# Router and norm work moved under the projections, gathers by expert pair, in a two-layer hybrid MoE kernel

### What does this kernel compute?

```python
# D_MODEL 2048, SEQ 256, 16 experts of width 512, top 2, one router shared by the layers
for l in range(2):
    ...
    h_lat = rms_norm(x, norm_mix[l]) * (1 + sc1) + sh1
    y_lat = even_mixer(...) if l == 0 else fourier_mixer(h_lat, fourier_w_out[0])
    x = x + gt1 * y_lat                       # output projection, 2048x2048
    tokens = rms_norm(x, norm_ffn[l]) * (1 + sc2) + sh2
    f = moe_ffn(tokens, router_w, router_b, exp_w_gate[l], exp_w_up[l], exp_w_down[l])
    x = x + gt2 * f

def fourier_mixer(h, w_out):                  # 8 channel groups of 256
    f = fftn(h.reshape(b, t, 8, 256), axes=(1, 3), norm='ortho').real
    return f.reshape(b, t, D_MODEL) @ w_out

def moe_ffn(h, ...):
    s = sigmoid(h @ router_w)                 # s + router_b picks group and two experts
    gates = ...                               # chosen s, normalised over the two
    for e in range(16):
        out += gates[:, e:e+1] * ((silu(h @ w_gate[e]) * (h @ w_up[e])) @ w_down[e])
```

### What does the change do?

- The ring has 14 slots instead of 12 (the fallback's own ring 2 instead of 4).
- While a projection computes tile j, TensorE also transposes tile j-1 of the new `x` and adds its product with the router matrix times the norm's gain; ScalarE squares the tile and copies the transposed rows to `htok`, VectorE adds the squares. Two small products give the sums per token. The router's product with the shift is formed once for both layers (`sbias`).
- A mixture starts with a reciprocal, the scores, and the choice; ScalarE scales the token rows by 1/rms. Gain and shift are applied where the gathered columns leave PSUM, half by ScalarE, half by VectorE. Gathers are per pair of experts, and the one-hot matrix of the first pair is made ahead of the rest.
- The Fourier stage transposes the raw `x` at once; 1/rms goes into the DFT matrix over positions, gain into the evacuation, the shift into the column of frequency zero.
- The last head pair's record goes out by SyncE's queue instead of GpSimd's.

```diff
-SLOTS = 12
+SLOTS = 14
...
+    def record_out(eng, hp, rec_sem, tri_sem):
+
+        for dr in range(2):
+            if dr:
+                eng.wait_ge(t_evac, hp * 3 + 1)
+                eng.dma_start(d["rec"][bass.ds(hp, 1)][0, :, 0:DIR_LEN], rec[:, 0:DIR_LEN]
...
+            record_out(sp, HP - 1, b.rec_last, b.tri_last)
...
-            record_out(HP - 1)
...
-            sp.wait_ge(b.tri_stored, 256 * HP)
+            sp.wait_ge(b.tri_stored, 256 * (HP - 1))
+            sp.wait_ge(b.tri_last, 256)
...
+def project(pe, b, p_o, o_evac, first=0, after=lambda j: None):
...
+        after(j)
...
+            def after(j):
+                if j == 2:
+                    pe.wait_ge(rg_ready, 1)
+                    pe.matmul(p_m[:, 2 * 96:2 * 96 + LAYERS * E], b.ones[:], rsum[:], start=True, stop=True
+                              ).then_inc(sb_ready, 1)
+                    turned.pe(pe, 0)
+                turned.pe(pe, j - 1)
+
+            project(pe, b, p_o, o_evac, first=2, after=after)
+            turned.pe(pe, KT - 1)
+            pe.wait_ge(sb_out, 1)
+            turned.pe_sums(pe)
...
+            dve.wait_ge(router_in, 32)
+            own.wait()
+            by_expert = lambda ap: ap.rearrange("p (k o) -> p k o", o=1).broadcast_to([P, KT, E])
+            for l in range(LAYERS):
+                own.inc(dve.tensor_tensor(b.rg[:, l], b.router[:], by_expert(mcol[:, l, 4 * KT:5 * KT]), ALU.mult))
+                link(dve.tensor_tensor(rs[:], b.router[:], by_expert(mcol[:, l, 3 * KT:4 * KT]), ALU.mult))
+                link(dve.tensor_reduce(rsum[:, l * E:(l + 1) * E], rs[:].rearrange("p k e -> p e k"), AX.X, ALU.add))
+            dve.sem_inc(rg_ready, 1)
             dve.wait_ge(x_in, 16)
             base = ring.uses
             for t in range(KT):
+                turned.dve(dve, t - 1)
                 dve.wait_ge(ring.used, base + t + 1)
                 dve.scalar_tensor_tensor(x[:, t, :], p_o[:, t % 2, 0:T], mcol[:, 0, 2 * KT + t:2 * KT + t + 1],
                                          x[:, t, :], ALU.mult, ALU.add).then_inc(o_evac, 1)
+                if t == 4:
+                    dve.wait_ge(sb_ready, 1)
+                    dve.tensor_copy(b.sbias[:].rearrange("p l e -> p (l e)"), p_m[:, 2 * 96:2 * 96 + LAYERS * E]
+                                    ).then_inc(sb_out, 1)
+            turned.dve_logits(dve)
...
     def act(self, act):
-        x, h = self.b.x, self.hT
-        for q in range(4):
-            act.activation(h[:, 4 * q:4 * q + 4, :], x[:, 4 * q:4 * q + 4, :], ACT.Square).then_inc(self.squared, 1)
+        for t in range(KT):
+            act.wait_ge(self.made, t + 1)
+            wait(act, self.added, t - 2)
+            act.activation(self.sq[:, t % 2, :] if t else self.acc[:], self.b.x[:, t, :], ACT.Square
+                           ).then_inc(self.squared, 1)
+            if t:
+                self.act_flip(act, t - 1)
+        self.act_flip(act, KT - 1)
         act.wait_ge(self.summed, 1)
-        act.activation(self.b.rms[:], self.p_sum, ACT.Sqrt, scale=1.0 / D, bias=self.b.eps[:, 0:1]
-                       ).then_inc(self.rooted, 1)
-        for k in range(0, KT, 2):
-            act.wait_ge(self.scaled, k // 4 + 1)
-            act.activation(h[:, k, :], h[:, k, :], ACT.Identity, bias=self.shift[:, k:k + 1],
-                           scale=self.gain[:, k:k + 1]).then_inc(self.done_act, 1)
-
...
+        act.activation(self.b.rstd[:], self.p_sum, ACT.Sqrt, scale=1.0 / D, bias=self.b.eps[:, 0:1])
+
+    def act_flip(self, act, t):
+        act.wait_ge(self.flipped, t + 1)
+        act.activation(self.b.htok[:, :, t * P:(t + 1) * P],
+                       self.p_flip[:, t % 2, 0:T].rearrange("p (a c) -> p a c", a=2), ACT.Copy
+                       ).then_inc(self.flip_out, 1)
+
+    def dve(self, dve, t):
+        if 0 < t < KT - 1:
+            dve.wait_ge(self.squared, t + 1)
+            wait(dve, self.added, t - 1)
+            dve.tensor_tensor(self.acc[:], self.acc[:], self.sq[:, t % 2, :], ALU.add).then_inc(self.added, 1)
+
+    def pe(self, pe, t):
+        b = self.b
+        pe.wait_ge(self.made, t + 1)
+        wait(pe, self.flip_out, t - 1)
+        for tt in range(2):
+            mm = pe.transpose(self.p_flip[:, t % 2, tt * P:(tt + 1) * P], b.x[:, t, tt * P:(tt + 1) * P], b.ident[:])
+        mm.then_inc(self.flipped, 1)
+        for tt in range(2):
+            mm = pe.matmul(self.p_log[:, tt, 0:E], b.x[:, t, tt * P:(tt + 1) * P], b.rg[:, self.l, t, :],
+                           start=t == 0, stop=t == KT - 1)
+        if t == KT - 1:
+            mm.then_inc(self.logits, 1)
+
+    def pe_sums(self, pe):
+        pe.wait_ge(self.added, KT - 2)
+        pe.wait_ge(self.squared, KT)
+        for tt in range(2):
+            for last, part in enumerate((self.acc[:], self.sq[:, (KT - 1) % 2, :])):
+                mm = pe.matmul(self.p_sum[:, tt:tt + 1], part[:, tt * P:(tt + 1) * P], self.b.ones[:, 0:1],
+                               start=not last, stop=bool(last))
         mm.then_inc(self.summed, 1)
 
...
+    def dve_logits(self, dve):
+        dve.wait_ge(self.logits, 1)
+        dve.tensor_copy(self.b.logit[:], self.p_log[:, :, 0:E])
...
-        quad = j // 4 + 1
-        if j % 4 == 0 and quad < QUADS:
-            return [("gather", quad, 0, 5)]
-        if j % 4 == 2 and quad < QUADS:
-            return [("gather", quad, 5, 9)]
+        if j % 2 == 0 and j // 2 + 1 < PAIRS:
+            return [("gather", j // 2 + 1)]
         if j % 2 == 1 and j >= 3:
-            return [("combine", (j - 3) // 2, 0, 8)]
+            return [("combine", (j - 3) // 2)]
...
-            norm.pe_sum(pe)
-
-            for k in range(KT):
-                norm.ready(pe, k)
-                mm = pe.matmul(p_x[0:E, 1, 0:T], b.router[:, k, :], hT[:, k, :], start=k == 0, stop=k == KT - 1)
-            mm.then_inc(logits, 1)
-            pe.wait_ge(scored, 1)
-            for tt in range(2):
-                mm = pe.matmul(p_t[:, 1, tt * E:(tt + 1) * E], sT[:, tt * P:(tt + 1) * P], b.ident[0:E, 0:E],
-                               start=True, stop=True)
-            mm.then_inc(score_turned, 1)
-            norm.pe_flip(pe)
-
             pe.wait_ge(chosen_ready, 1)
             pe.matmul(p_t[:, 0, 0:E], b.before[:], chosen[:, 0, :], start=True, stop=True)
             pe.matmul(p_t[:, 0, E:2 * E], b.before[:], chosen[:, 1, :], start=True, stop=False)
             pe.matmul(p_t[:, 0, E:2 * E], b.ones[:], chosen[:, 0, :], start=False, stop=True).then_inc(counted, 1)
-            pe.wait_ge(hot_ready, 1)
+            pe.wait_ge(hot_first, 1)
             pe.wait_ge(act_clear, 1)
-            norm.flips_out(pe)
-
-            def gather(quad, r0, r1):
-
-
+
+            def gather(pair):
+
+                if pair:
+                    pe.wait_ge(hot_ready, 1)
                 wait(pe, c_evac, 8 * combined[0])
-                wait(pe, g_evac, 9 * quad + r0)
-                for r in range(r0, r1):
-                    if r >= r0 + 2:
-                        pe.wait_ge(g_evac, 9 * quad + r - 1)
-                    if r < 8:
-                        for j in range(2):
-                            k = 2 * r + j
+                wait(pe, g_act, 3 * pair)
+                wait(pe, g_dve, 2 * pair)
+                for r in range(ROUNDS):
+                    if r in (2, 4):
+                        pe.wait_ge(g_act, 3 * pair + r // 2)
+                    if r == 3:
+                        pe.wait_ge(g_dve, 2 * pair + 1)
+                    if r < 4:
+                        pe.wait_ge(token_scaled, 2 * (r // 2) + 2)
+                        for j in range(4):
+                            k = 4 * r + j
                             for tt in range(2):
-                                mm = pe.matmul(p_x[:, r % 2, j * 4 * CAP:(j + 1) * 4 * CAP],
-                                               htok[:, tt, k * P:(k + 1) * P], hot[:, tt, 4 * quad:4 * quad + 4, :],
+                                mm = pe.matmul(p_x[:, r % 2, j * 2 * CAP:(j + 1) * 2 * CAP],
+                                               htok[:, tt, k * P:(k + 1) * P], hot[:, tt, 2 * pair:2 * pair + 2, :],
                                                start=tt == 0, stop=tt == 1)
                     else:
-                        pe.wait_ge(hotq_ready, quad + 1)
-                        for pair in range(2):
-                            for tt in range(2):
-                                mm = pe.matmul(p_x[:, 0, (pair * 2 + tt) * P:(pair * 2 + tt + 1) * P],
-                                               hotq[:, tt, 2 * pair:2 * pair + 2, :], b.ident[:], start=True, stop=True)
+                        pe.wait_ge(hotq_ready, pair + 1)
+                        for tt in range(2):
+                            mm = pe.matmul(p_x[:, 0, tt * P:(tt + 1) * P], hotq[:, tt], b.ident[:],
+                                           start=True, stop=True)
                     mm.then_inc(g_ready, 1)
```

(171 more changed lines are left out.)

125 lines of the change are left out of this document (49 added, 76 removed).

### Where does the old version spend its time?

One profiled execution on the slowest core, in us unless ns is written; L12 is line 12 of the kernel. 1 busy time (PEld: TensorE's weight loads), 2 busy tenths in 40 slices (PEclk: granted clock), 3 DMA queues, 4 the chain that ended last, 5 costly groups with the idle time before them and its releaser, 6 DMA issues. The chain is left out here.

```text
span 2549.1 us, 30560 instructions
## 1 busy us (share of the span) xinstructions
PE 2231.4 (88%) x12134; PEld 1182.9 (46%) x12134; DVE 838.0 (33%) x1698; ACT 438.1 (17%) x797; POOL 233.1 (9%) x445
## 2 busy tenths in 40 slices
PE   5599999889869887676979999998789899999986
PEld 1144444334434545565854444433478654444333
DVE  2013444678747963234020111111230201111112
ACT  2122222222211133330021011100120210111000
POOL 1101333322220001220000000000000000000000
PEclk9699999999879998778989999999999899999999
DMA  9778999988467963618417999999814269999995
GB/s 348 300 278 344 365 357 368 371 342 322 148 233 293 405 251 134 250 19 323 149 66 290 421 421 420 421 422 421 360 34 150 82 251 422 420 421 421 421 421 222
DMA packets 129704, 771.73 MB, mean 303 GB/s; under 512 B 33072, under 2 KB 39200, under 8 KB 43056
## 3 DMA queue, kind: packets, MB, share of 16 engines
q1 hardware_dynamic: 101584, 721.23, 69.9%
q0 software_dynamic: 9328, 39.09, 4.3%
q10 hardware_dynamic: 18672, 9.72, 1.5%
HBM read 727.18 MB, written 42.80 MB: 302 GB/s over the span
## 5 line engine op out<-in xcount | busy, mean ns | idle before, releaser
L1900 PE MATMUL p_gu<-ring,hg 128*64 128x512 f32 x2048 | 452.7, 597 | 27.3 <-DMA ring<-in_experts 25.9
L487 PE MATMUL p_in<-arena 128*128 128x512 f32 (+1 forms) x896 | 352.5, 541 | 9.4 <-DVE rkv L783 6.6
L1900 PEld LDWEIGHTS p_gu<-ring,hg 128*64 128x64 f32 x2048 | 147.6, 138 | 309.9 <-issue 307.6
L487 PEld LDWEIGHTS p_in<-arena 128*128 128x128 f32 x896 | 167.0, 193 | 203.3 <-issue 190.2
L1921 PE MATMUL p_d<-ring,uT 128*64 128x512 f32 x1024 | 228.2, 595 | 4.4 <-DMA ring<-in_experts 2.1
L454 PE MATMUL p_mod<-arena,scol 128*32 128x512 f32 x1216 | 172.1, 651 | 52.5 <-DMA arena<-in_mod_w 28.4
L2089 DVE TENSOR_TENSOR act_g<-act_g,p_gu 64x512 f32<-64x512 f32 x32 | 22.1, 692 | 529.5 <-ACT act_g L1992 529.5
L1921 PEld LDWEIGHTS p_d<-ring,uT 128*64 128x64 f32 x1024 | 71.4, 137 | 144.5 <-issue 130.8
L1936 PE MATMUL p_x<-comb,mixT 128*128 128x256 f32 x512 | 127.6, 392 | 12.1 <-DVE x L2076 5.8
L2084 DVE COPY mixT<-p_d 64x1024 f32<-64x1024 f32 x32 | 39.3, 1227 | 268.1 <-PE p_d L1921 268.1
L1878 PE MATMUL p_x<-mixT,htok 128*128 128x256 f32 x512 | 117.5, 390 | 5.8 <-DVE mixT L2066 5.8
(11 more groups left out here) (325 smaller groups left out, 2170.3 us busy)
## 6 DMA issues: line engine op xcount, KB each, us to landing
ring<-in_experts SPq DMA_DIRECT2D x384, 1024.0 KB, 19.6
arena<-in_mod_w SPq DMA_DIRECT2D x192, 1024.0 KB, 8.0
arena<-in_w_in SPq DMA_DIRECT2D x38, 1024.0 KB, 7.5
scratch_rec<-rec POOLq DMA_DIRECT2D x8, 2180.0 KB, 13.7
ring<-in_w_out SPq DMA_DIRECT2D x16, 1024.0 KB, 19.9
ring<-in_f_out SPq DMA_DIRECT2D x16, 1024.0 KB, 19.6
arena<-scratch_rec SPq DMA_DIRECT2D x4, 3592.0 KB, 13.4
rec_rc<-scratch_rec SPq DMA_DIRECT2D x4, 3592.0 KB, 17.2
```

What stands on the lines that cost most here:

```text
L487: mm = pe.matmul(p_in[:, bank, 0:cols.stop - cols.start], wring[:, slot, k * P:(k + 1) * P], hT[:, k, cols], start=k == 0, stop=k == KT - 1)
L1900: mm = pe.matmul(p_gu[side * C:side * C + C, j % 2, :], hg[:, (j // 4) % 2, k, (j % 4) * CAP:(j % 4 + 1) * CAP], w[side][:, kk * NB:(kk + ...
```

### What were the times without the change?

| what | value |
|---|---|
| time, median of 3 | 2549.72 us (2545.1 to 2550.05) |
| profiled execution, its span | 2550.74 us, 2549.1 us |
| TensorE busy | 2231.4 us, 88% |
| VectorE, ScalarE, GpSimd busy | 33%, 17%, 9% |
| read from HBM | 727.18 MB |
| expert weights | 384 transfers of 1 MB |
| granted clock over the run | 0.939 |

### Faster or slower?

New time over old: 0.971, so faster.

| | before | after |
|---|---|---|
| time, median | 2547.41 us (4 runs) | 2474.35 us (4 runs, 2468.36 to 2476.41) |
| ratio after/before | | 0.971, 95% interval 0.9686 to 0.9734 |
| span of the profiled execution | 2549.1 us | 2474.7 us |
| granted clock over the run | 0.939 | 0.944 |

What follows compares the result with a forecast made beforehand. From layer 0's output projection on, TensorE bounds projections and entries, the weight stream the mixtures. Sum 2 x 17 + 2 x 3 + 8 + 3 - 5 = 46 us less: 2504 us, range 2485 to 2530.

Steps and rivals of the forecast that it cites:

- That the weight stream rules the mixtures, so that the first freed slot counts: In mixtures the weight stream limits at 421 GB/s, so what counts is how early the first gate/up product frees a slot.
- The entry shrinks by 31 us: At each mixture's entry, last x tile to first gate/up product: 24 us instead of 55.0 us, 31 us less.
- The work moved under a projection costs 14 us each: Inside each projection, four transposing and four router instructions cost TensorE 0.9 us per tile, 14 us per projection.
- The last record's stores are worth 0 to 5 us, 3 taken: Stores of the last head pair's record, moved to SyncE's queue: 0 to 5 us less, 3 us in the sum.
- Two slots give 5 us per stream, the further gather eats the slack, 3 us per mixture: Mixture loops: 2 MB filled ahead saves 5 us; one more gather, some 7.5 us of TensorE, leaves 3 us credited.
- x comes 5 us later behind two more slots: Layer 0: the two slots' 2 MB go ahead of x, whose arrival ends a 12.2 us wait: plus 5 us.
- The Fourier entry shrinks by 8 us: Fourier entry of 24.0 us: 8 us less, with squares under the transposes, scaling on the DFT matrix and evacuations.
- The strongest way to the other side: In the loops, 128-column gathers stay at 0.246 us per instruction, adding 110 us in all, time 2614 us; slower 0.04.

### Why was the prediction wrong?

The direction and the main mechanism held; the sizes in the sum did not. It forecast 46 us less and 2504 us, with 2485 us as its low end, and 73 us less came (2474.35 us). What failed is the size of four terms: the last record's stores were put at 3 us and gave 10.3 us; the work under a projection was put at 14 us and cost 9.4 us; an entry was put at 31 us and gave 34.0 and 33.6 us; and the loops with the end of mixture 0 were put at 6 us and gave 16.3 us. The main cause of the measured outcome is the entry of the two mixtures: from the last x tile to the first gate/up product 55.0 and 54.6 us before, 21.0 us after in both, 67.6 us together. Each us there moves the start of the weight stream, and with it the rest. Two to three us per entry may be the clock and not the change: in the kernel before with only the last record's stores moved, the entries, unchanged in code, took 52.3 and 52.4 us at a granted clock of 0.90 instead of 0.84.

- **That the weight stream rules the mixtures, so that the first freed slot counts**, held. With a second pair gathered ahead of the loop, the entries grew by 9.4 and 9.7 us, the loops stayed at 436.9 and 437.7 us, and the kernel took 2490.17 us.
- **The entry shrinks by 31 us**: it shrank by 34.0 and 33.6 us, 5.6 us more than summed. The prediction left 24 us of it; 21.0 us were left. Its own pieces add up to 22.3 us and not 24, a slip of 1.7 us in the addition. Of the pieces, the turned tile, sums, barrier and scores took 5.0 us instead of 6.0, routing with the first one-hot 6.4 us instead of 6.8, the first gather 9.6 us instead of 9.5.
- **The work moved under a projection costs 14 us each**, resting on four transposing instructions per tile. This step failed: a float32 transpose is one instruction and not two like a product, so two per tile, and a tile pays 0.59 us instead of 0.9. The two transposes take 0.22 us of it; with four it would be 0.81 us, an estimate from this row, so the count is the larger part of the miss. The projection of layer 1 grew by 9.4 us. The Trainium skill, "TensorE: Matmul & The Clock Gate", section "Part 4: PE-mode transpose", describes a transpose as one matmul in its own mode; the trace agrees, with 32 instructions for the 32 transposes of a stage, where the 32 router products show as 64. That this work is hidden by nothing was right: with it put behind the projection instead, projection plus entry stayed the same within 0.3 us, at 2477.66 us. So for the transposes and router products overlap earned nothing, and of the 34.0 us of an entry 9.1 us only changed place. 9.9 us are the first gather and one-hot for two experts instead of four and all. The other 15.0 us are the norm over 256 columns and the router products with 256 moving columns, which went away, and the sums of squares: TensorE took 8.86 us to add them up behind the last tile, and now ScalarE squares and VectorE adds (0.42 and 0.43 us per tile) under a projection in which TensorE is busy throughout. That part is overlap, on engines that idled there. No run splits the 15.0 us into smaller and hidden work.
- **The last record's stores are worth 0 to 5 us, 3 taken**: the term was mis-sized by 7.3 us. The next stage starts 10.3 us earlier. With only these stores moved to SyncE the kernel ran at 0.9953 of its time before, 12 us less with an interval of 7 to 17 us (medians 2534.44 and 2548.12 us), and the next stage started 9.2 us earlier. The cost was not the issuing of the stores but the barrier behind them, which opened 11.1 us after GpSimd's last issue and 1.1 us after SyncE's.
- **Two slots give 5 us per stream, the further gather eats the slack, 3 us per mixture**: the loops gave 6.0 and 4.8 us. Before, TensorE idled 18.0 us in loop 0 and now 5.3 us, so the added gather fitted into the slack almost whole. Taking the slots back to 12 put the loops back to 442.0 and 443.1 us.
- **x comes 5 us later behind two more slots**: 6.3 us against the kernel before, 5.5 us against the new kernel with 12 slots. A toll of the same kind was missed: the DFT tables also queue behind the slots loaded ahead (12.7 and 15.5 us to landing, 7.5 and 10.3 us with 12 slots), VectorE waited 5.04 us for the later of them (the one it needed had landed 3.2 us sooner, but one semaphore counts both), and this took back most of what was left of the slots' gain. With 12 slots the whole kernel took 2476.23 us, the same as with 14.
- **The Fourier entry shrinks by 8 us**: 7.3 us, and 1.7 us came back in the DFTs. Without the wait for the table it would have been about 12 us: 11.6 us instead of 16.7 us were left with 12 slots.
- **Not in the sum at all**: after mixture 0, the step from the last cast of the overflow count to the Fourier stage takes 3.8 us instead of 9.0 us, in three variants of the new kernel as well, and 9.3 us where only the record was moved. So it comes with the new code and not with the slots. In mixture 1 the same step takes 6.5 us before and 6.7 us after. What makes it is open; the traces hold one hint. Within this step of mixture 0 the DMA queues that the profile names instruction moved three packets in both kernels with the long step and none in the four with the short one. With 14 slots most of it is not kept, since the scaling of the DFT matrix then waits 5.04 us for the tables.
- **The strongest way to the other side**, 128-column gathers as slow per instruction as 256-column ones, did not happen: 64 of them take 7.49 us in the loop, 0.117 us each.

By term, what the sum missed against the span of the two traces is 7.3 us for the record, 5.6 us for the entries, 7.8 us for the projections, and 10.3 us for loops and the end of mixture 0, less 2.4 us of the Fourier stage: 28.6 us, within rounding the step from 46 us to 74.4 us. No single term broke the range. It was too narrow, and four of its terms were cautious on the same side.

### What carries over to other kernels?

Where a saturated weight stream sets the length of a loop, price a change by when the stream starts, and shrink what stands ahead of the first freed slot, down to the smallest gather. Moving work under a stage helps only if the engine that does it is idle there: moving the transposes and router products under a projection that keeps TensorE busy was worth nothing, while the squares and their sums cost nothing there on ScalarE and VectorE. More slots in hand pay only if nothing needed at a stage's start queues behind them: they gained 10 us in the loops and gave back 10.6 us in front of x and of the DFT tables. Where the first use needs only one of two tables, a semaphore of its own should save the wait for the other (some 3 us here by the landing times, not run). And look at the gap behind the last issue of each engine at a barrier, not only at the issues.

### What did the runs show of the hardware?

- GpSimd at a barrier behind its own stores: the next stage began 11.1 us after its last issue; with SyncE as the issuer of the same 18 stores, 1.1 us. The issues themselves are no cheaper on SyncE: eight took 4.70 us on GpSimd in the kernel before and 5.38 us on SyncE in the kernel after. The Trainium skill, "DMA: Bandwidth & Descriptors", section "Issuing engines are not separate DMA queues", says that starting DMAs on other engines saves only the sequencer's time, usually small beside the transfer. At this barrier more than that was saved: the next stage started 9.2 us earlier with only the issuing engine, and with it the kind of queue, changed.
- TensorE's clock fell at the entries in both kernels, after stretches in which the engine did little. In the kernel before it was busy for 0.04 us from 1306 to 1308 and stood at 0.50, the level of 1.2 GHz, from 1310; in the kernel after it was busy for 0.55 us from 1302 to 1304 and stood at 0.50 from 1306. Windows over the entry of mixture 0, of the kernel before and then of the kernel after:

```profile
1306.00:1323.00 17.00, 10.48 (x33) 3.66 (x32) 8.97 (x13) 6.30 (x11) 0.00 (x0) 0.70 0.00 0
```

```profile
1300.30:1311.70 11.40, 3.70 (x27) 3.41 (x25) 6.15 (x29) 6.99 (x11) 0.94 (x1) 0.70 0.25 92
1311.70:1321.30 9.60, 9.60 (x69) 9.47 (x69) 4.15 (x9) 3.01 (x8) 2.47 (x2) 0.82 0.01 2
```

  The granted clock, the column behind GpSimd's, is 0.70, between the level of 1.2 GHz and that of 2.4 GHz. The first gather begins at the lower level and takes 9.14 us, where the same 64 instructions take 7.49 us at 1.00 in the loop. The shorter entry did not avoid this. Where the clock falls differs between two kernels whose code is the same in this stretch: the 32 products of the sums of squares took 8.86 us in the kernel before, with the clock at 0.63 and 0.52 from 1298 to 1302, and 7.17 us at 1.00 in the kernel with only the stores moved.
